# State-to-output tables built by GpSimd in three lots, instead of by VectorE set by set

## The edit

The six operations that make Pm leave VectorE's `tables`. GpSimd makes them in seven operations for each set (the fused last one becomes two): sets 0 to 2 behind prefix block 9, 3 to 5 behind block 10, 6 and 7 behind block 11. A new semaphore tells the end of all 8 sets. `s5_rows`, the first two norms' roots on ScalarE, and SyncE's weight loads of the first tile wait for it.

```diff
--- before.py
+++ after.py
@@ -345,6 +345,7 @@
     s_kvc = sem("kvcache")
     s_wkv = sem("w_kv_cast")
     s_tz = sem("last_table_read")
+    s_ptab = sem("state_rows_tables")
     s_isq = sem("first_squares")
     s_rj = sem("joined_copied")
     s_msq = sem("memory_squares")
@@ -858,6 +859,7 @@
             j, ncn = t["j"], t["nc"]
             if k == 0:
                 pe.wait_ge(s_sbf, j + 1)
+                pe.wait_ge(s_ptab, 1)
             ap, fs = slot_op(("y", j, k))
             for gl in range(8):
                 g = k * 8 + gl
@@ -1093,6 +1095,7 @@
             p, fr = full_wait(ac, ("n", a, b))
             if i < 2:
                 ac.wait_ge(s_tabs, 1)
+                ac.wait_ge(s_ptab, 1)
             rstd_wait(i)
             if hn is None:
                 src, dst = p[:, 0:n], rstd[:, i % 2, 0:n]
@@ -1648,14 +1651,7 @@
             tt(TB, pwb(3), vb(bcv(2)), ALU.mult)
             v.scalar_tensor_tensor(out=ZI, in0=TA, scalar=-1.0, in1=TB, op0=ALU.mult, op1=ALU.subtract).then_inc(s_zt, 1)
             v.wait_ge(s_zt, e + 1)
-            pr = Pm[:, 0, 2 * e:2 * e + 2, :].rearrange("p g (i h) -> p g i h", i=8)
-            pi = Pm[:, 1, 2 * e:2 * e + 2, :].rearrange("p g (i h) -> p g i h", i=8)
-            tt(TA, pwb(4), vb(bcv(2)), ALU.mult)
-            tt(TB, pwb(5), vb(bcv(3)), ALU.mult)
-            tt(pr, TA, TB, ALU.subtract)
-            tt(TA, pwb(4), vb(bcv(3)), ALU.mult)
-            tt(TB, pwb(5), vb(bcv(2)), ALU.mult)
-            stt(pi, TA, -1.0, TB, ALU.mult, ALU.subtract)
+
         def chunk_tables(e):
             for gh in range(2):
                 ap, fr = full_wait(v, ("sett", e, gh))
@@ -2210,6 +2206,30 @@
             if j + 1 < NM:
                 pooling(mains[j + 1])
 
+        def state_rows_table(e):
+            po_.wait_ge(s_zt, 1)
+            if e >= 4:
+                full_wait(po_, ("k", 1))
+                full_wait(po_, ("v", 1))
+            TA, TB = (a.rearrange("p (g i h) -> p g i h", g=2, i=8) for a in rtmp)
+
+            def pwb(idx):
+                return pws[:, idx, 2 * e:2 * e + 2, :].unsqueeze(3).broadcast_to([128, 2, 8, 16])
+
+            def vb(ap3):
+                return ap3[:, 2 * e:2 * e + 2, :].unsqueeze(2).broadcast_to([128, 2, 8, 16])
+
+            pr, pi = (Pm[:, i, 2 * e:2 * e + 2, :].rearrange("p g (i h) -> p g i h", i=8) for i in range(2))
+            tt(TA, pwb(4), vb(bcv(2)), ALU.mult)
+            tt(TB, pwb(5), vb(bcv(3)), ALU.mult)
+            tt(pr, TA, TB, ALU.subtract)
+            tt(TA, pwb(4), vb(bcv(3)), ALU.mult)
+            tt(TB, pwb(5), vb(bcv(2)), ALU.mult)
+            tt(TA, TA, TB, ALU.add)
+            step(po_.tensor_single_scalar(out=pi, in_=TA, scalar=-1.0, op=ALU.mult))
+            if e == 7:
+                po_.memset(tick[:, 2:3], 0.0).then_inc(s_ptab, 1)
+
         def load_block(k):
             if k >= 3:
                 full_wait(po_, ("px", k - 3, 3))
@@ -2253,6 +2273,9 @@
                 cast_weights(CASTS_AT[k])
             if k == 8:
                 turns()
+            if k >= 9:
+                for e in (0, 1, 2) if k == 9 else (3, 4, 5) if k == 10 else (6, 7):
+                    state_rows_table(e)
         po_.wait_ge(s_mset, 1)
         po_.wait_ge(s_const["sst"], 16)
         po_.wait_ge(s_const["ph"], 16)
@@ -2340,6 +2363,7 @@
         sp.wait_ge(s_kvst[0], 16)
         sp.wait_ge(s_kvst[1], 16)
         sp.wait_ge(s_tabs, 1)
+        sp.wait_ge(s_ptab, 1)
         sp.wait_ge(s_rot, 1)
         for t in mains:
             j = t["j"]
```

## The program it belongs to

```python
def layer(x, mk, mv, ssm_re, ssm_im, pool_buf, conv_buf, pos0, p):
    h = rmsnorm(x, p['g_pre1'])
    z = h @ p['w_in']                       # [S5 input 512 | pooling 256 | queries 256]
    y_ssm, ... = s5_scan(u_ssm, ssm_re, ssm_im, ...)   # complex diagonal state space
    y_ssm = gelu(y_ssm); y_ssm = y_ssm * sigmoid(y_ssm @ w_glu + b_glu)
    y_pool, pool_new = multiscale_pool(u_pool, ...)
    y_mem = memory_attention(q_mem, mk, mv)
    gates = sigmoid(h @ w_gate + b_gate)
    merged = sum of gates * (branch @ w_br)
    x = x + rmsnorm(merged @ w_out, g_post1)
    h2 = rmsnorm(x, g_pre2)
    x = x + rmsnorm(conv_ffn(h2), g_post2)
# s5_scan: h[t] = A h[t-1] + B u[t] (complex, 32 groups x 16 channels, 64 states each),
#          y[t] = Re(C h[t]) + D u[t];  BATCH 2 x SEQ 8192 x D_MODEL 1024, 16 samples of 16 steps
```

## The kernel as it stood

| what (core 3, the slowest) | value |
|---|---|
| median of 3 runs | 1479.55 us |
| profiled execution: its time, and its span | 1488.67 us, 1487.1 us |
| busy PE / DVE / ACT / POOL | 84% / 51% / 42% / 25% of the span |
| window 225 to 250 us: PE / DVE / POOL busy | 20.63 / 12.88 / 1.29 us |
| window 250 to 275 us: PE / DVE / POOL busy | 16.30 / 15.70 / 0.00 us |
| DMA share, windows 240 to 265 / 265 to 290 / 290 to 315 / 315 to 340 us | 0.98 / 0.45 / 0.50 / 0.92 |
| GpSimd's next two casts (L2226) begin | 246.47 us |
| Exp of tile 0's first norm (ACT L1103) | 0.64 us, begins at 262.33 us |
| set 4: its transposes on PE begin, its second mask product on DVE | 177.89 us, 180.46 us |
| squares' stage of block 8 ends on PE (it releases ACT L1116) | 189.76 us |

### One profiled run, no edit

The page is one execution under the profiler, slowest core; times in us unless marked ns, Lnnn a source line. Parts: engine busy times, 40 slices in busy tenths (PEclk is TensorE's granted clock), DMA queues, the critical chain, the costliest instruction groups (busy, mean ns, idle before and its releaser), DMA issues.

```text
span 1487.1 us, 29304 instructions; the slowest of 8 cores (1468.6 to 1487.1 us)
## 1 busy us (share of the span) xinstructions
PE 1248.1 (84%) x10368; PEld 963.8 (65%) x10368; DVE 753.8 (51%) x1530; ACT 625.9 (42%) x1327; POOL 371.6 (25%) x472
## 2 busy tenths in 40 slices
PE   2999968868896999899869987997788889959992
PEld 0566645646683778678647875785577777827782
DVE  6765685485244553723555548335445472245513
ACT  3633423232353554434525442354467333345431
POOL 0658550273232000124400002244000031430003
PEclk9978877879896999989979998998899998969996
DMA  9795976669998997453313233523132244313341
GB/s 194 120 128 75 129 107 152 97 116 174 158 182 161 179 188 157 153 202 107 115 57 138 92 107 136 199 100 113 58 129 101 99 156 130 106 52 129 120 136 62
DMA packets 39774, 190.12 MB, mean 128 GB/s; under 512 B 9040, under 2 KB 9936, under 8 KB 25936
## 3 DMA queue, kind: packets, MB, share of 16 engines
q1 hardware_dynamic: 25984, 143.68, 30.2%
q0 software_dynamic: 13648, 44.57, 23.3%
HBM read 223.56 MB, written 39.65 MB: 177 GB/s over the span
## 4 chain that ended last, share of the span: by engine, by line
PE 59%; DVE 15%; issue 10%; ACT 7%; POOL 4%; DMA 3%; DVEq 0%; ACTq 0%; POOLq 0%; SPq 0%
PE ps L548 43%; PE ps L593 2%; ACT s_arena L1369 2%; PE ps L615 2%; DVE s_arena L1995 2%; DVE s_arena L1987 2%; PE ps L868 2%; DVE s_arena L1865 2%; POOL s_arena L2182 2%; DMA s_arena<-wsrc 2%; PE ps L639 1%; PE ps L640 1%; PE ps L866 1%; DMA s_wA<-wbf 1%; PE ps L562 1%
## 5 line engine op out<-in xcount | busy, mean ns | idle before, releaser
L548 PE MATMUL ps<-s_arena,s_wA 128*128 128x260 bf16 (+1 forms) x6784 | 844.7, 283 | 109.6 <-DVE s_arena L1987 42.7
L548 PEld LDWEIGHTS ps<-s_arena,s_wA 128*128 128x128 bf16 x6784 | 665.7, 100 | 263.6 <-issue 145.3
L2182 POOL TENSOR_TENSOR s_arena<-s_arena 128x520 f32<-128x520 f32 (+1 forms) x64 | 103.1, 1641 | 651.7 <-DVE s_arena L1902 651.7
L1911 DVE SCALAR_TENSOR_TENSOR s_arena<-s_arena,ps 128x520 f32<-128x520 f32 (+1 forms) x96 | 66.8, 697 | 183.1 <-ACT s_arena L1235 87.5
L1995 DVE SCALAR_TENSOR_TENSOR s_arena<-s_arena,s_prm 128x520 f32<-128x520 f32 (+1 forms) x88 | 67.2, 764 | 182.0 <-ACT s_ahist L1374 182.0
L1235 ACT ACTIVATE s_arena<-ps,s_hbias 128x520 f32<-128x520 f32 (+1 forms) x96 | 66.6, 696 | 168.5 <-PE ps L548 168.5
L1902 DVE SCALAR_TENSOR_TENSOR s_arena<-s_arena,s_prm,s_rstd 128x520 f32<-128x520 f32 (+1 forms) x64 | 81.5, 1320 | 98.9 <-ACT s_rstd L1103 98.4
L1357 ACT COPY s_arena<-s_ahist 128x2 f32<-128x2 f32 x132 | 21.0, 191 | 211.7 <-PE ps L548 210.3
L1080 ACT ACTIVATE s_sq<-s_arena 128x520 bf16<-128x520 f32 (+1 forms) x120 | 74.4, 634 | 19.6 <-POOL s_arena L2182 9.9
L1369 ACT ACTIVATE s_arena<-ps,s_prm 128x520 f32<-128x520 f32 (+1 forms) x132 | 81.2, 658 | 0.0
L593 PE MATMUL ps<-s_arena,s_wA 128*128 128x512 bf16 x192 | 53.5, 434 | 29.0 <-ACT s_arena L1413 28.9
(11 more groups left out here) (240 smaller groups left out, 1593.5 us busy)
## 6 DMA issues: line engine op xcount, KB each, us to landing
s_wA<-wbf SPq DMA_DIRECT2D x84, 1024.0 KB, 5.5
s_wA<-wbf SPq DMA_DIRECT2D x32, 704.0 KB, 4.9
wbf<-wsrc POOLq DMA_DIRECT2D x21, 1024.0 KB, 25.5
s_wA<-xpre POOLq DMA_DIRECT2D x12, 1024.0 KB, 11.2
s_wB<-wbf SPq DMA_DIRECT2D x20, 512.0 KB, 7.1
s_arena<-xT SPq DMA_DIRECT2D x3, 2080.0 KB, 11.5
yT<-s_arena SPq DMA_DIRECT2D x3, 2080.0 KB, 6.5
wbf<-wsrc POOLq DMA_DIRECT2D x8, 704.0 KB, 31.2
```

The source lines that it names most:

```text
L548: ins = pe.matmul(ap[:, hf, 0:hn], lh, rh[:, hf * hn:(hf + 1) * hn], start=kc == 0, stop=kc == kcn - 1)
L1911: v.scalar_tensor_tensor(out=halves(dst, t), in0=halves(gate[:, ot % 4, :], t), scalar=1.0, in1=ap[:, :, 0:hn], op0=ALU.add, op1=ALU.mult) ...
L2182: po_.tensor_tensor(out=x[:, ot, 0:n], in0=x[:, ot, 0:n], in1=tf[:, u % 3, 0:n], op=ALU.add).then_inc(s_x2, 1)
```

## Timing with the edit

The edit cost 0.82% of the run time.

The changed kernel took 1494.78 us (median of 9 runs, 1482.42 to 1499.23) against 1479.42 us for the kernel before (9 runs): ratio 1.0082, 95% interval 1.0048 to 1.0117 (the ratios are worked out from the single runs and differ a little from those of the medians). Measured twice more beside the kernel before, on other occasions, it was slower by less: 1.0017 (1.0004 to 1.0031) and 1.0021 (1.0008 to 1.0033), or 2.5 to 3 us. Runs in which a whole die took longer at a much lower granted clock are left out of all ratios, medians and means here.

The account below looks back on a forecast made before the run. Up to the last prefix blocks TensorE was taken to mostly bound the kernel, with VectorE on the chain for parts of sets 5 and 6 and the block sums. Terms -0.2 + 0.4 + 0.8 = +1.0 us gave 1480.5 us, range 1477.5 to 1486.0.

Parts of the forecast that it names:

- Moving Pm gives VectorE almost nothing back: Around prefix block 8: only set 5's Pm lies on the chain and TensorE ends block 8 at 189.76 us; gain about 0.2 us.
- Beside a busy GpSimd VectorE slows by 0.05 us an operation: In set 6: VectorE's SBUF-to-SBUF operations take 0.47 instead of 0.42 us beside a busy GpSimd, costing some 0.4 us.
- The last set ends at 264.5 us and delays the root by 3 us: Before the first tile: ScalarE's first root begins at 264.7 instead of 261.54 us, making the tile 0.5 to 1 us late.
- The late casts cost nothing: Two weight casts start 18 us later, while the DMA engines were half idle, and should cost nothing.
- The sum, +1.0 us: Whole kernel: -0.2 for moved work, +0.4 for VectorE's slowing, +0.8 for the late first tile, giving +1.0 us.
- The strongest way to slower: GpSimd's tables: broadcast operands make each operation 0.95 us, last set ends near 271.5 us, first tile 7 us late, 1486.5 us.

## Afterwards

### Why the prediction was wrong

**The main cause.** The 15.4 us of the first measurement (1494.78 against 1479.42 us) are two losses, and the larger begins before any work that was moved. The same kernel, measured twice more, was only 2.8 and 3.8 us slower (1483.40 against 1480.62 us, 1483.54 against 1479.70 us). The other 12 us or so are those of cores at a low granted clock: in 8 of the 9 first runs one to four cores had a mean granted clock of 0.895 to 0.906. The profiles show where they lost it. Cores 2, 3, 6 and 7 of the profiled execution stood at 0.81 from 74 us to 235 us, but for one or two stretches at 0.5, and ended prefix block 8 at 187 to 191 us; the other four stood at 1.00 and ended it at 177 to 178 us. The kernel before shows the same in its own profile (188 to 190 against 178 to 180 us), and up to 100 us, where VectorE makes its first Pm, both kernels do the same work. So within an execution the change did not start it. From block 8 on the mean core of the first profile took 1300.6 us, and of the two later ones 1300.3 and 1300.2 us, against 1294.1 us in the kernel before: the change's own loss was the same on all three occasions. Why the low clock came in 8 of 9 runs then, and in one of the 75 compared runs of the changed kernel and its variants later, stays open.

**The change's own loss.** It is 5.3 and 6.1 us in the mean span of the cores, and the larger part is that GpSimd's tables hold up the start of the first tile. Counted from the end of prefix block 8, its normalised input came 3.3 to 3.7 us late in the three profiles of the changed kernel (mean of eight cores). With the first root on ScalarE freed from waiting for GpSimd's last set it came only 1.4 us late, and the mean span was up by 2.8 instead of 5.3 us. With GpSimd making four sets instead of eight, behind everything that VectorE does on the chain, it was level (+0.1 us), and the mean span was up by 3.0 instead of 6.1 us. About 3 us thus lie behind the first tile's start: from the end of its first normalisation on, the mean core took 2.7 to 2.8 us longer in the changed kernel's three profiles and 3.2 us with the four sets. They were not foreseen. Lost clock, span x (1 - mean granted clock), is up by 1.6 to 3.9 us in every variant, and one place of it is seen in tile 3. But it is not shown to be all of the rest: with tables that began behind set 6 alone the first tile's 5.4 and the lost clock's 3.7 us would make 9.1, and the mean span rose by 6.1 us. Why the clock is lower is open too.

Point by point:

- *Moving Pm gives VectorE almost nothing back, because TensorE's block 8 ends just as late: about 0.2 us.* Right for the core that it was read from: on core 3 the second mask product of set 5 came 0.88 us later on a trace that stood 1.1 us later, so 0.2 us. But this core stood at a granted clock of 0.81 there. On the four cores at 1.00, counted from block 8's end, it came 1.4 us earlier. In the kernel before it stood 4.6 us behind block 8's end on these and only 3.1 us on the cores at 0.81, so VectorE's part of the stage showed where TensorE ran at full clock.
- *Beside a busy GpSimd VectorE slows by 0.05 us an operation, 0.4 us in all.* This step failed. It was read from VectorE beside GpSimd's multiplications by a scalar; in the kernel before, VectorE and then GpSimd:

```profile
146.15 0.48 DVE L1476 TENSOR_TENSOR s_wB<-s_wB 128x256 f32<-128x256 f32 x1
149.72 0.48 DVE L1476 TENSOR_TENSOR s_wB<-s_wB 128x256 f32<-128x256 f32 x1
```

```profile
149.56 0.59 POOL L2093 TENSOR_SCALAR s_arena<-s_cst,s_arena 128x128 f32<-128x128 f32 x1
150.14 0.59 POOL L2091 TENSOR_SCALAR s_arena<-s_cst,s_arena 128x128 f32<-128x128 f32 x1
```

  Beside GpSimd operations with two inputs in SBUF the same operation took 0.65 to 0.76 us instead of 0.42. Set 6 cost 1.8 us more, and TensorE, which stood idle for it, ended block 10 later by 1.2 us in the mean; with GpSimd's tables begun only behind set 6, block 10 ended 1.1 us earlier than in the kernel before. The Trainium skill's page "GPSIMD Engine Reference", section Specifications, says that GpSimd shares its SBUF interfaces with VectorE and contends with VectorE's instructions that have two SBUF inputs. The trace agrees: the block sums' products, with one input in PSUM, stayed at 0.69 us, and so did the reductions with their one input at 0.68 us, both beside GpSimd's tables.
- *The last set ends at 264.5 us and delays the root by 3 us, of which VectorE feels 0.5 to 1 us.* The mechanism was right and the size off. A set took 6.0 us and not 5.7, and the lot behind block 10 could begin only at 238.8 instead of 235.8 us, 1.1 us of it because the whole trace of this core stood later and 1.8 us by the contention just told. The last set ended at 269.1 us. VectorE was ready at 269.5 us and waited until 270.84. Over all cores the wait was worth 2.1 us at the first tile, measured by taking it away.
- *The late casts cost nothing.* Right within 1 us: in a kernel whose tables began behind set 6 and whose first root did not wait for the last set, putting the two casts back to their old time left the mean span at +5.6 against +4.7 us, and with the first small weight load on time as well at +5.7.
- *The sum, +1.0 us.* The terms that were named came to +3.5 us at the first tile (+1.4 by contention and the moved work together, +2.1 by the root). No term stood for the 3 us behind the first tile's start, nor for cores that run a part of the kernel at a lower granted clock, which made most of the first measurement. That one was put at nothing without a reason, though core 3's profiled span of 1487.1 us stood beside a median time of 1479.55 us.
- *The strongest way to slower: GpSimd's operations at 0.95 us each, the first tile 7 us late, 1486.5 us.* Such a chain did come about, but by a late beginning of the lots rather than by slow operations: the kernel whose tables began behind set 6 had the first tile at +5.4 us. Its time was 1484.78 us, 4.2 us over the kernel before and not 7.

The range, 1477.5 to 1486.0 us, held the two later medians and not the first. That it held them owes something to luck: the mean core lost 5.3 and 6.1 us, and the slowest less than that. What the range left out was that cores at a low granted clock early on put the slowest core 15 us over the fastest, although the profile before showed spans of 1468.6 to 1487.1 us.

### What to carry to other kernels

Moving work to an idle engine is not free when it shares memory paths with the engine that is relieved: find in the trace an overlap with the same kinds of operands on both sides, since an overlap with a lighter operation told 0.05 us where 0.3 us was true. Before tables are moved late, look at whose memory their inputs hold: here a root of one tile had to wait for the last of 56 operations because it overwrote the input of one set, and a wait for that set alone gave 2.5 us of mean span back. If a slower engine is used at all, give it only as much as it ends before the next consumer is due; four sets did that and eight did not. Even so nothing was won here: with four sets the ratio was 1.0010 (0.9996 to 1.0023), and on the cores at full granted clock VectorE's relief had brought block 8's end forward by no more than 0.2 to 1.1 us. And before a prediction is read off one core's profile, compare the cores' granted clocks: here the slowest core was one of four that stood at 0.81 in the very stage that was changed.

### What the runs showed of the hardware that was not expected

- VectorE and GpSimd slow each other only with certain operands: VectorE 0.42 to 0.65 and 0.76 us with both inputs in SBUF, unchanged 0.69 us with one in PSUM, 0.47 us beside GpSimd's multiplication by a scalar; the first tile's normalisation went from 5.46 to 6.79 us, GpSimd's pair from 1.38 to 1.95 us. The Trainium skill's page "SBUF — State Buffer", section "SBUF: two separate sides", calls this an exclusive lock for the whole instruction. The trace doesn't bear out whole instructions taking turns, as it records them: from 218.81 to 224.22 us VectorE ran seven operations, 2.9 us at their free rate, and GpSimd from 219.18 to 223.94 us some 4.3 us of busy time, which is 7.2 us in 5.4 us. Beside GpSimd's scalar multiplications, one every 0.58 us without a gap, VectorE's operations took only 0.47 us. Whether a part of each instruction excludes the other engine these runs don't tell.
- On core 5 the same stretch of tile 3 ran its 16 products in 1.96 us in the kernel before and in 3.37 us in the changed one, with TensorE busy throughout in both. TensorE had run the narrow products of `s5_rows` (0.2 to 0.3 us each) between the groups, in both kernels, before the granted clock fell from 1.00 to 0.69 (mean of the window at 1230 us) in the kernel before and to 0.68 (window at 1220 us) in the changed one. With equal work and no wait that a trace shows, a core can thus take a few microseconds more; that the change 1000 us earlier brings this about is not shown.
- Two cores of a die can stand at a granted clock of 0.81 for over 100 us while the other two stand at 1.00: cores 2 and 3, and 6 and 7, from 74 us on in the first profiles of both kernels. They ended prefix block 8 some 8 to 14 us later than the others.
- In the kernel before the slowest core stood 5.4 us over the mean of the cores, in the changed one 2.9 us, so a loss of 5.3 us on the mean core appeared as 2.8 us in the time.
